# Both token tiles' attention scores back to back, then both causal masks, in four attention units

## The chip, the core and the metric

One core of a Trainium2 chip runs the whole kernel. The metric is the device time of one execution in microseconds (us). Below, TensorE is the matrix engine (PE in the profile, PEld for its weight loads), VectorE is DVE, ScalarE is ACT, GpSimd is POOL, and SP is the queue that issues most transfers. PSUM is the memory that TensorE writes its results to; it has eight banks here, `ps[:, 0]` to `ps[:, 7]`.

## What is computed

A two-layer decoder on 256 tokens of width 1024. Each layer is a mixer, a cross-attention to 256 memory tokens and a feed-forward part. What the change touches is the attention in the two mixers. Since there are 256 tokens and the blocks of the block attention have 256 keys, and the windows and the selection of the sparse attention reach all keys too, both come down to causal attention over the own 256 tokens, with a head width of 64:

```python
s_own = jnp.einsum('bhqd,bhkd->bhqk', qc, k_own) * scale
m_own = (pos_own[None, :] <= tq[:, None])[None, None]
p = masked_softmax(s_own, m_own).astype(v.dtype)
return jnp.einsum('bhqk,bhkd->bhqd', p, v_own)
```

Block attention (layer 0) has 12 heads. Sparse attention (layer 1) has 16 query heads in 4 groups, with a branch for selected blocks, a branch for the window and a branch over 15 compressed blocks. The feed-forward part is dense in layer 0 (width 2816) and picks 2 of 8 experts in layer 1 (width 3584 each).

## The kernel before

The five engines each run their own list of instructions, in the order in which the code writes them, and wait for each other through semaphores (`wait_ge`, `then_inc`). Nothing reorders the work: the order around the change is written out by hand, once for TensorE, once for ScalarE and once for VectorE.

Tokens are handled in two tiles, tt = 0 and tt = 1, of 128. Attention runs in **units** of four heads: units 0 to 2 are block attention (`moba_scores`, L1132), units 0 to 7 of sparse attention follow in layer 1 (`nsa_scores`, L1344; the order of calls is at L1378 to L1460). For each unit and tile:

- TensorE computes the scores of four heads (`scores`, matmuls at L960). Tile 0 needs 128 keys, tile 1 needs 256. A head has only 64 rows, so two heads lie in the two halves of the array's rows. Then it adds the causal mask with two bf16 matmuls over all 128 rows (L964) and signals `scores_ready`. The scores of tile 0 lie in banks 0 and 1, those of tile 1 in banks 2 and 3.
- VectorE takes the negated row maxima (`tops`, L2286) and signals `nmax_ready`.
- ScalarE takes the exponentials (`exps`, L1727), four instructions for four heads, and signals `probs_ready`.
- TensorE transposes the probabilities (`turn_probs`, L931), into bank 4, which ScalarE copies out (L1653), or bank 5, which VectorE copies out (L2188). A unit has three blocks to turn: k = 0 (tile 0) and k = 2 (tile 1, last keys) by bank 4, k = 1 (tile 1, first keys) by bank 5. Before a bank is written again TensorE waits in `bank_free` for its last copy.
- TensorE multiplies them with the values (`weighted`, L1010); VectorE normalises (L2316 and L2325).

The scores of unit a, tile tt, overwrite those of unit a - 1. Before them TensorE waits until the exponentials of the same tile of unit a - 1 are done:

```python
if a:
    pe.wait_ge(probs_ready, 2 * a - 1 + tt)
```

The waits on the other engines are in order too: ScalarE's list has the exponentials of both tiles of each unit, with copies in between (for block attention `exps(0, ...)` with `moba_q(2)` in between, then `exps(1, ...)` with the copy of a turned block in between). VectorE's list has `tops(1, True, between=weighted_pools)`: maxima of tile 0, then the scaling of the pooled channels (L2456), then the maxima of tile 1. In the block attention of unit 1 TensorE computes `pool_weights` (L1123) between the scores of the two tiles. In sparse attention, VectorE's list around the change reads nsa_top(1, 0), mlp_gelu, nsa_block(0), nsa_top(1, 1), and later nsa_top(2, 0), compressed, nsa_top(2, 1), nsa_block(1). `compressed` on TensorE (L1302, L1306) fills bank 5, and on VectorE (L2647, L2650) empties it.

Of the kernel before, what the change touches and what calls it, by code (L numbers as in the profile page):

```python
# [29 lines left out]
P = 128  # L30
D = 1024
S = 256
TT = S // P
# [87 lines left out]
def build(nc, x, mem, positions, norm_g, mem_g, final_g, w_in_ab, pool_w, pool_scale, w_out_ab,  # L121
# [4 lines left out]
    with ctx:  # L126
        def sb(name, shape, dt=F32):
            return ctx.enter_context(nc.sbuf_tensor(name, shape, dt))

        def sem(name):  # L130
            return ctx.enter_context(nc.semaphore(name))
# [12 lines left out]
        h = tokens.enter_context(nc.sbuf_tensor("h", [P, TT, D], F32))  # L144
# [3 lines left out]
        identb = sb("identb", [P, P], BF16)  # L148
        causal = sb("causal", [P, P], BF16)
# [101 lines left out]
        moba_qT = att[:, 0:1536].rearrange("p (i j s) -> p i j s", i=MOBA_UNITS, j=2)  # L251
        moba_kT = att[:, 3072:4608].rearrange("p (i j s) -> p i j s", i=MOBA_UNITS, j=2)
        nsa_probs = [att[:, 4608:6144], att[:, 3072:4608]]
        nsa_qT = att[:, 0:2048].rearrange("p (m j s) -> p m j s", m=4, j=2)
        nsa_kT = att[:, 2048:3072].rearrange("p (g b s) -> p g b s", g=2, b=2)
# [45 lines left out]
        ps = ctx.enter_context(nc.psum_tensor("ps", [P, 8, 512], F32))  # L301
# [11 lines left out]
        scores_ready, nmax_ready, probs_ready = sem("scores_ready"), sem("nmax_ready"), sem("probs_ready")  # L313
# [442 lines left out]
        def _(pe):  # L756
# [185 lines left out]

                return [u[:, tt, c:c + P] for c in cols for tt in range(TT)]

            def scores(q_of, k_of, is_causal, between=None, q_stands=None, tts=range(TT)):

                if 0 in tts:
                    scores.k += 1
                a = scores.k - 1
                for tt in tts:  # L950
                    if tt and between is not None:
                        between()
                    keys = P if is_causal and tt == 0 else S
                    if a:
                        pe.wait_ge(probs_ready, 2 * a - 1 + tt)
                    for j in range(2):
                        if tt == 0 and q_stands is not None:
                            q_stands(j)
                        for par in range(2):
                            mm = pe.matmul(ps[:, 2 * tt + par, j * keys:(j + 1) * keys], q_of(par, j)[:, tt * P:(tt + 1) * P],  # L960
                                           k_of(par, j)[:, 0:keys], start=(j == 0), stop=not is_causal, skip_group_check=True)
                    if is_causal:
                        for par in range(2):
                            mm = pe.matmul(ps[:, 2 * tt + par, 0:2 * keys].rearrange("p (h k) -> p h k", h=2)[:, :, keys - P:keys],  # L964
                                           identb[:, :], causal[:, :].unsqueeze(1).to_broadcast([P, 2, P]),
                                           start=False, stop=True, skip_group_check=True)
                    mm.then_inc(scores_ready, 1)
            scores.k = 0

            def turn_probs(a, buf, is_causal, between=None, only=None, last=False):  # L970
# [50 lines left out]
            def half_of(par):  # L1021
                return slice(par * DH, (par + 1) * DH)
# [9 lines left out]
            def cross(layer, fresh):  # L1032

                def q_stands(j):
                    pe.wait_ge(acc_free[j], acc.n[j])

                turned_q(fresh, second_k if layer == 0 else None)
                a = scores.k
                scores(lambda par, j: x_qT[half_of(par), j, :], lambda par, j: x_kT[layer][half_of(par), j, :], False,
                       q_stands=q_stands)  # L1040
                keep_going(6, 10)
# [58 lines left out]
            for pr in range(2):  # L1100
                for g in (2 * pr, 2 * pr + 1):
                    at = (g % 2) * DH
                    for st in range(TT):
                        mm = pe.matmul(ps[at:at + DH, 6, pr * S:(pr + 1) * S], u[:, st, g * DH:(g + 1) * DH], band[:, g, st, :],
                                       start=(st == 0), stop=(st == TT - 1), skip_group_check=True)
# [26 lines left out]
            def moba_scores(i, between=None):  # L1132
                pe.wait_ge(act_turn_done, i + 2)
                pe.wait_ge(dve_turn_done, i + 2)
                scores(lambda par, j: moba_qT[half_of(par), i, j, :], lambda par, j: moba_kT[half_of(par), i, j, :], True, between)

            def moba_weighted(i, tts=range(TT)):
                weighted(i, lambda k, c: home_block(MOBA_OTHER if i == 1 else None, k, c),
# [8 lines left out]
            moba_turn(1)  # L1147
            x_stands()
            moba_scores(0)
            moba_turn(2)  # L1150
            moba_scores(1, pool_weights)
            turn_probs(0, probs[0], True, only=TWO_BLOCKS)

            def first_rows():

                turn_probs(0, probs[0], True, only=LAST_BLOCK)
                moba_weighted(0, [0])

            moba_scores(2, first_rows)
            turn_probs(1, probs[1], True, only=TWO_BLOCKS)  # L1160
            pe.wait_ge(pooled_ready, 2)
# [64 lines left out]
            for b in range(4):  # L1226
                pe.matmul(ps[:, b, 0:2], zeros[:, 0:DH].bitcast(BF16), zeros[:, 0:1].bitcast(BF16), start=True, stop=False,
                          skip_group_check=True)
# [25 lines left out]
            for j, (c0, n) in enumerate(IN_C):  # L1254
# [3 lines left out]
                if j == 2:  # L1258
                    for tt in range(TT):
                        pe.wait_ge(acc_free[tt], acc.n[tt] - 2)  # L1260
                    for v, c0 in enumerate((KC0, VC0)):
                        for g in range(GROUPS):
                            for tt in range(TT):
                                for r in range(2):
                                    mm = pe.matmul(ps[r * DH:(r + 1) * DH, 4 + v, g * P + tt * DH:g * P + (tt + 1) * DH],
                                                   u[:, tt, c0 + g * DH:c0 + (g + 1) * DH], ident[:, r:P:2],
                                                   start=True, stop=True, skip_group_check=True)
# [28 lines left out]
            def compressed():  # L1296

                pe.wait_ge(hid_ready, 1)
                bank_free(dve_turn_full, dve_turn_done)
                for at in (0, DH):  # L1300
                    for kc in range(2):
                        pe.matmul(ps[at:at + DH, 5, 0:GROUPS * NCMP], w2[:, 0, kc, :], hidT[:, 0, kc, :],  # L1302
                                  start=(kc == 0), stop=(kc == 1))
                for p in range(2):
                    for kc in range(2):
                        mm = pe.matmul(ps[0:8 * NCMP, 5, (p + 1) * DH:(p + 2) * DH], hid_v[:, kc, p, :], w2[:, 1, kc, :],  # L1306
                                       start=(kc == 0), stop=(kc == 1))
                mm.then_inc(dve_turn_full, 1)
                t.next(dve_turn_full)
# [31 lines left out]

            nsa = scores.k

            def nsa_scores(a, tt):  # L1344

                p, hp, br = a // 4, a // 2 % 2, a % 2
                pe.wait_ge(act_turn_done, q_stand[2 * p + hp])
                pe.wait_ge(dve_turn_done, k_stand[p])
                scores(lambda par, j: nsa_qT[half_of(par), 2 * p + hp, j, :], lambda par, j: nsa_kT[half_of(par), p, br, :], True, tts=[tt])

            def nsa_weighted(a, tt):

                p, br = a // 4, a % 2
                if a == 0 and tt == 1:
                    pe.wait_ge(gelu_ready, 1)
                weighted(nsa + a, lambda k, c: home_block(NSA_OTHER if a in IN_OTHER else None, k, c),
                         lambda par, j, kc: v_heads[:, kc, 4 * br + 2 * p + par, :], True, tts=[tt])

            def nsa_probs_turn(a, k):
                turn_probs(nsa + a, nsa_probs[a % 2], True, only=slice(k, k + 1), last=a == 7)  # L1360
# [8 lines left out]
            def nsa_turn_q(m):  # L1369

                act_turn(pairs_of((m * 256, m * 256 + P)))
                q_stand[m] = t.value(act_turn_full)
# [9 lines left out]
            nsa_turn_k(1)  # L1382
            x_stands()
            nsa_scores(0, 0)
            hidden(range(7, 10))
            nsa_scores(0, 1)
            nsa_turn_q(3)
            hidden(range(10, 16))
            nsa_probs_turn(0, 0)
            nsa_scores(1, 0)  # L1390
            nsa_probs_turn(0, 1)
            nsa_probs_turn(0, 2)
            nsa_scores(1, 1)
            nsa_turn_q(1)
            nsa_weighted(0, 0)
            hidden_turn()
            nsa_weighted(0, 1)
            nsa_scores(2, 0)
            nsa_probs_turn(1, 0)
            compressed()  # L1400
            nsa_scores(2, 1)
            nsa_weighted(1, 0)
            nsa_probs_turn(1, 2)
            nsa_probs_turn(1, 1)
# [94 lines left out]
            for q in range(PARTS):  # L1499
                for tt in range(TT):  # L1500
                    if q == 0:
                        pe.wait_ge(first_sel_ready, tt + 1)
                    for k in (2 * q, 2 * q + 1):
                        mm = pe.matmul(ps[:, FIRST_BANKS[q], (k % 2) * P:(k % 2 + 1) * P], xs[:, tt, k * P:(k + 1) * P],
                                       first_sel[:, tt, :], start=(tt == k % 2 == 0), stop=(tt == TT - 1), skip_group_check=True)
# [136 lines left out]
        def _(sc_):  # L1642
# [318 lines left out]
            root()  # L1961
            high(MID_FIRST, 3)
            project_in(range(MID_FIRST, MID_FIRST + len(IN_C)), [n for _, n in IN_C], c_pieces)
            turned_block(qcT[2], scale=SCALE)
            turned_block(qcT[0], scale=SCALE)
# [210 lines left out]
        def _(ve):  # L2176
# [413 lines left out]
            step(ve.memset(kcmpT[:, :, :].rearrange("p m n -> p (m n)"), 0.0))  # L2590
            step(ve.memset(X[:, :, 1, GROUPS - 1, 15, :], 0.0))
            project_in(range(MID_FIRST, MID_FIRST + len(IN_C)), [n for _, n in IN_C], c_pieces, split_kv)
            def rotate_k(c0):

# [394 lines left out]
```

## Time and profile before

| | |
|---|---|
| median of 3 runs | 1506.23 us (1506.19 to 1507.39) |
| the profiled execution | 1506.24 us, of which the span of the core's work is 1504.4 us |
| TensorE busy | 1488.4 us, 99% of the span |
| VectorE, ScalarE busy | 1231.2 us (82%), 1074.5 us (71%) |
| block attention | about 90 to 115 us |
| sparse attention | about 415 to 487 us |

Times in the rows are microseconds from the start of the span. A row of the timeline gives the start, the time from there to the end of the last instruction of the row, the engine, the line, the operation with what it writes and reads, and how many instructions were merged. In brackets stands how long the engine sat idle before it and who ended that. Since matmuls are pipelined, the end of one overlaps the next; the distance between the starts of two rows is the better measure of what a group costs.

### The profile page before, as it was taken

How to read it: one execution, taken by the hardware profiler on the slowest of the kernel's cores; microseconds unless marked ns; L12 is line 12 of the kernel's file. 1: busy time of each engine (PE TensorE's matmuls, PEld its weight loads, DVE VectorE, ACT ScalarE, POOL GpSimd, SP SyncE). 2: the span in 40 equal slices, each digit the busy share in tenths (PEclk: the TensorE clock that was granted, in tenths of full speed). 3: DMA queues.
4: the chain of work that ended last, by engine and by line, in shares of the span. 5: the costliest groups of instructions: out<-in, count | busy, mean ns of one | idle time of the engine just before them, and what ended most of it. 6: DMA issues, size and time to landing. Idle time of an engine off the chain costs nothing.

```text
span 1504.4 us, 21138 instructions
## 1 busy us (share of the span) xinstructions
PE 1488.4 (99%) x7409; PEld 1229.4 (82%) x7409; DVE 1231.2 (82%) x1357; ACT 1074.5 (71%) x1324; POOL 65.0 (4%) x91
## 2 busy tenths in 40 slices
PE   9999999999999999999999999999999999999997
PEld 7888788888888888888888888888888888888885
DVE  5666655556668689999999999999999999999997
ACT  5666644445445578788888888888888888888886
POOL 6000000000000000200000000000000000000101
PEclk9999999999999999999999999999999999999999
DMA  9801656585531479999999999999999999999980
GB/s 346 333 0 57 225 173 207 205 312 197 168 113 35 162 255 399 341 413 411 376 369 398 375 377 390 378 370 377 391 379 367 396 381 360 407 376 363 404 326 29
DMA packets 203803, 448.98 MB, mean 298 GB/s; under 512 B 6714, under 2 KB 37540, under 8 KB 203684
## 3 DMA queue, kind: packets, MB, share of 16 engines
q1 hardware_dynamic: 199792, 432.19, 77.6%
q0 software_dynamic: 3664, 15.74, 2.7%
q8 instruction: 35, 0.57, 0.1%
q10 hardware_dynamic: 292, 0.31, 0.1%
q14 instruction: 20, 0.16, 0.0%
HBM read 442.45 MB, written 9.97 MB: 301 GB/s over the span
## 4 chain that ended last, share of the span: by engine, by line
PE 97%; DVE 1%; ACT 1%; issue 0%; POOLq 0%; POOL 0%; DVEq 0%; ACTq 0%
PE ps L1531 20%; PE ps L1536 20%; PE ps L1533 20%; PE ps L816 8%; PE ps L819 8%; PE ps L824 8%; PE ps L1010 2%; PE ps L931 2%; PE ps L1561 2%; PE ps L960 1%; PE ps L786 1%; PE ps L1284 1%; PE ps L964 0%; PE ps L893 0%; PE ps L1512 0%
## 5 line engine op out<-in xcount | busy, mean ns | idle before, releaser
L2884 DVE TENSOR_TENSOR w_lo<-ring,w_hi 128x1024 fp32r<-128x1024 f32 x672 | 810.9, 1223 | 55.4 <-ACT w_hi L2091 19.0
L2091 ACT ACTIVATE w_hi<-ring 128x1024 fp32r<-128x1024 f32 x672 | 711.5, 1061 | 170.4 <-PE ps L1536 170.2
L1531 PE MATMUL ps<-w_hi,x_hi 128*128 128x512 f32 x896 | 354.4, 396 | 0.0
L1533 PE MATMUL ps<-w_hi,x_lo 128*128 128x512 f32 x896 | 349.3, 390 | 0.0
L1536 PE MATMUL ps<-w_lo,x_hi 128*128 128x512 f32 x896 | 276.2, 389 | 0.4 <-DVE w_lo L2884 0.4
L2201 DVE TENSOR_TENSOR f_w_lo<-ring,f_w_hi 128x1024 fp32r<-128x1024 f32 (+1 forms) x139 | 169.0, 1223 | 114.3 <-ACT f_w_hi L1667 113.6
L1667 ACT ACTIVATE f_w_hi<-ring 128x1024 fp32r<-128x1024 f32 (+1 forms) x139 | 145.3, 1053 | 115.7 <-PE ps L824 115.2
L1536 PEld LDWEIGHTS ps<-w_lo,x_hi 128*128 128x128 f32 x896 | 168.1, 188 | 36.8 <-DVE w_lo L2884 0.8
L1533 PEld LDWEIGHTS ps<-w_hi,x_lo 128*128 128x128 f32 x896 | 168.4, 188 | 33.3
L1531 PEld LDWEIGHTS ps<-w_hi,x_hi 128*128 128x128 f32 x896 | 168.3, 188 | 33.4
L816 PE MATMUL ps<-f_w_hi,hT_hi 128*128 128x512 f32 (+2 forms) x448 | 172.2, 386 | 0.3 <-DVE hT_lo L2211 0.2
L1531 PE MATMUL ps<-w_hi,a_hi 128*128 128x512 f32 x440 | 171.9, 391 | 0.0
L1533 PE MATMUL ps<-w_hi,a_lo 128*128 128x512 f32 x440 | 171.3, 389 | 0.0
L819 PE MATMUL ps<-f_w_hi,hT_lo 128*128 128x512 f32 (+2 forms) x448 | 170.5, 383 | 0.0
L1536 PE MATMUL ps<-w_lo,a_hi 128*128 128x512 f32 x440 | 135.6, 389 | 0.0
L824 PE MATMUL ps<-f_w_lo,hT_hi 128*128 128x512 f32 (+2 forms) x448 | 116.5, 383 | 0.0
L816 PEld LDWEIGHTS ps<-f_w_hi,hT_hi 128*128 128x128 f32 x448 | 84.2, 188 | 17.9 <-issue 1.0
L819 PEld LDWEIGHTS ps<-f_w_hi,hT_lo 128*128 128x128 f32 x448 | 84.2, 188 | 15.8
L1536 PEld LDWEIGHTS ps<-w_lo,a_hi 128*128 128x128 f32 x440 | 82.6, 188 | 17.3
L1531 PEld LDWEIGHTS ps<-w_hi,a_hi 128*128 128x128 f32 x440 | 82.6, 188 | 16.9
L1533 PEld LDWEIGHTS ps<-w_hi,a_lo 128*128 128x128 f32 x440 | 82.6, 188 | 16.9
L824 PEld LDWEIGHTS ps<-f_w_lo,hT_hi 128*128 128x128 f32 x448 | 82.3, 188 | 16.1
(337 smaller groups left out, 1204.5 us busy)
## 6 DMA issues: line engine op xcount, KB each, us to landing
ring<-in_moe_w_gate SPq DMA_DIRECT2D x56, 2048.0 KB, 10.3
ring<-in_moe_w_up SPq DMA_DIRECT2D x56, 2048.0 KB, 10.3
ring<-in_moe_w_down SPq DMA_DIRECT2D x56, 2048.0 KB, 10.0
ring<-in_ffn_w_gate SPq DMA_DIRECT2D x11, 1024.0 KB, 5.3
ring<-in_ffn_w_up SPq DMA_DIRECT2D x11, 1024.0 KB, 7.5
ring<-in_ffn_w_down SPq DMA_DIRECT2D x11, 1024.0 KB, 5.1
ring<-in_w_in_ab SPq DMA_DIRECT2D x4, 2048.0 KB, 12.8
ring<-in_w_in_c SPq DMA_DIRECT2D x4, 2048.0 KB, 12.6
```

The source lines that it names most:

```text
L816: one = pe.matmul(out, hi, f_w_hi[:, st, at:at + n], start=start, stop=False, skip_group_check=True)
L819: pe.matmul(out, lo, f_w_hi[:, st, at:at + n], start=False, stop=False, skip_group_check=True)
L824: mm = pe.matmul(out, hi, f_w_lo[:, st, at:at + n], start=False, stop=stop, skip_group_check=True)
L931: mm = pe.transpose(ps[0:width, b, j * rows_:(j + 1) * rows_], blk, ident[0:rows_, 0:rows_])
L1010: mm = pe.matmul(ps[:, 6 + tt, c * DV:(c + 1) * DV], to(slot_of(is_causal, j), c), v_of(c // 2, c % 2, kc), start=(n == 0), stop=(n == len ...
L1531: pe.matmul(ps[:, bnk, :], hi, w_h, start=first_ and (bnk != part.open), stop=False, skip_group_check=True)
L1533: pe.matmul(ps[:, bnk, :], lo, w_h, start=False, stop=False, skip_group_check=True)
L1536: mm = pe.matmul(ps[:, bnk, :], hi, w_lo[:, st, at:at + 512], start=False, stop=last, skip_group_check=True)
L1667: sc_.activation(f_w_hi[:, high.k % F_STAGES, 0:width], ring[:, slot % RING, at:at + width], ACT.Copy).then_inc(f_hi_ready, 1)
L2091: sc_.activation(w_hi[:, high_e.k % STAGES, :], raw(slot, q), ACT.Copy).then_inc(hi_ready, 1)
L2201: ve.tensor_tensor(f_w_lo[:, st, 0:width], ring[:, slot % RING, at:at + width], f_w_hi[:, st, 0:width].bitcast(F32), ALU.subtract).then_in ...
L2884: ve.tensor_tensor(w_lo[:, st, :], raw(slot, q), w_hi[:, st, :].bitcast(F32), ALU.subtract).then_inc(lo_ready, 1)
```

## The change

`scores` gets an argument `masks_last`. With it, the score matmuls of both tiles are issued first, and then the masks of tile 0 and of tile 1, each with its `scores_ready`. Units 0 and 1 of block attention use it (there `pool_weights` stays between the scores of the two tiles), and units 1 and 2 of sparse attention, where the two calls of `nsa_scores` are merged into one at the place of the first.

```diff
-            def scores(q_of, k_of, is_causal, between=None, q_stands=None, tts=range(TT)):
+            def scores(q_of, k_of, is_causal, between=None, q_stands=None, tts=range(TT), masks_last=False):
+
+                def masks(tt, keys):
+
+                    for par in range(2):
+                        mm = pe.matmul(ps[:, 2 * tt + par, 0:2 * keys].rearrange("p (h k) -> p h k", h=2)[:, :, keys - P:keys],
+                                       identb[:, :], causal[:, :].unsqueeze(1).to_broadcast([P, 2, P]),
+                                       start=False, stop=True, skip_group_check=True)
+                    mm.then_inc(scores_ready, 1)
...
-                    if is_causal:
-                        for par in range(2):
-                            mm = pe.matmul(ps[:, 2 * tt + par, 0:2 * keys].rearrange("p (h k) -> p h k", h=2)[:, :, keys - P:keys],
-                                           identb[:, :], causal[:, :].unsqueeze(1).to_broadcast([P, 2, P]),
-                                           start=False, stop=True, skip_group_check=True)
-                    mm.then_inc(scores_ready, 1)
+                    if not is_causal:
+                        mm.then_inc(scores_ready, 1)
+                    elif not masks_last:
+                        masks(tt, keys)
+                if masks_last:
+                    masks(0, P)
+                    masks(1, S)
...
-                scores(lambda par, j: moba_qT[half_of(par), i, j, :], lambda par, j: moba_kT[half_of(par), i, j, :], True, between)
+                scores(lambda par, j: moba_qT[half_of(par), i, j, :], lambda par, j: moba_kT[half_of(par), i, j, :], True, between,
+                       masks_last=(i < 2))
...
             nsa_probs_turn(0, 0)
-            nsa_scores(1, 0)
+            nsa_scores(1, 0, 1)
             nsa_probs_turn(0, 1)
             nsa_probs_turn(0, 2)
-            nsa_scores(1, 1)
             nsa_turn_q(1)
             nsa_weighted(0, 0)
             hidden_turn()
             nsa_weighted(0, 1)
-            nsa_scores(2, 0)
+            nsa_scores(2, 0, 1)
             nsa_probs_turn(1, 0)
             compressed()
-            nsa_scores(2, 1)
             nsa_weighted(1, 0)
             nsa_probs_turn(1, 2)
             nsa_probs_turn(1, 1)
```

The lists of ScalarE and VectorE are not changed.

## Rows read from the trace of the kernel before

**Rows 1.** The page: busy time of each engine, and the chain that ended last.
```profile
PE 1488.4 (99%) x7409; PEld 1229.4 (82%) x7409; DVE 1231.2 (82%) x1357; ACT 1074.5 (71%) x1324; POOL 65.0 (4%) x91
...
PE 97%; DVE 1%; ACT 1%; issue 0%; POOLq 0%; POOL 0%; DVEq 0%; ACTq 0%
```

**Rows 2.** Stretches: bounds, length, busy time of each engine (instructions), PEclk (granted TensorE clock), DMA, GB/s.
```profile
92.80:105.00 12.20, 12.14 (x107) 9.00 (x106) 8.48 (x13) 9.84 (x26) 0.00 (x0) 1.00 0.01 1
...
1485.00:1490.00 5.00, 4.24 (x21) 3.09 (x20) 4.53 (x5) 3.96 (x5) 0.00 (x0) 1.00 0.02 5
...
1500.00:1504.40 4.40, 0.00 (x0) 0.00 (x0) 0.66 (x1) 0.45 (x1) 1.00 (x1) 0.55 0.62 238
```

**Rows 3.** Timeline, block attention, unit 0 (start, us, engine, line, operation, xcount).
```profile
92.99 0.72 PE L960 MATMUL ps<-att 64*128 64x128 f32 x8
...
93.64 0.39 PE L964 MATMUL ps<-causal,identb 128*128 128x256 bf16 x2
...
93.96 1.13 PE L960 MATMUL ps<-att 64*128 64x256 f32 x8
94.06 0.69 DVE L2286 TENSOR_REDUCE nmax<-ps 128x4 f32<-128x512 f32 x1 [0.28 <-PE ps L964]
94.79 1.14 ACT L1727 ACTIVATE att<-ps,nmax 128x128 f32<-128x128 f32 x4 [0.34 <-DVE nmax L2286]
...
95.02 0.39 PE L964 MATMUL ps<-causal,identb 128*128 128x256 bf16 x2
...
95.25 1.04 PE L931 MATMUL ps<-ident,u 128*128 128x128 f32 x8
95.45 1.23 DVE L2286 TENSOR_REDUCE nmax<-ps 128x4 f32<-128x1024 f32 x1 [0.70 <-PE ps L964]
...
96.71 2.60 ACT L1727 ACTIVATE att<-ps,nmax 128x256 f32<-128x256 f32 x8 [0.23 <-DVE nmax L2286]
```

**Rows 4.** Timeline, block attention, from the scores of unit 1, tile 1.
```profile
98.32 0.88 DVE L2456 TENSOR_SCALAR u<-ps,small 128x256 f32<-128x256 f32 x2 [0.33 <-PE ps L1123]
...
98.33 1.13 PE L960 MATMUL ps<-att 64*128 64x256 f32 x8
...
99.63 1.04 PE L931 MATMUL ps<-ident,att 128*128 128x128 f32 x8
...
100.60 0.71 PE L960 MATMUL ps<-att 64*128 64x128 f32 x8
...
101.09 1.56 ACT L1727 ACTIVATE att<-ps,nmax 128x256 f32<-128x256 f32 x4 [0.23 <-DVE nmax L2286]
...
102.84 1.13 PE L960 MATMUL ps<-att 64*128 64x256 f32 x8
```

**Rows 5.** Timeline, sparse attention, around the scores of unit 1.
```profile
426.98 0.71 PE L960 MATMUL ps<-att 64*128 64x128 f32 x8
...
427.86 1.04 PE L931 MATMUL ps<-ident,att 128*128 128x128 f32 x8
...
428.93 0.60 ACT L1653 ACTIVATE band<-ps 128x512 f32<-128x512 f32 x1 [0.70 <-PE ps L931]
...
430.12 0.60 PE L931 MATMUL ps<-ident,u 128*128 128x128 f32 x4
```

**Rows 6.** Timeline, sparse attention, from the second scores of unit 2.
```profile
433.45 0.71 PE L960 MATMUL ps<-att 64*128 64x128 f32 x8
...
435.24 1.05 PE L1306 MATMUL ps<-w,kvm 128*120 128x64 f32 x8
...
436.33 0.39 DVE L2647 COPY kcmpT<-ps 64x30 f32<-64x30 f32 x2 [0.91 <-PE ps L1306]
...
438.27 1.23 DVE L2286 TENSOR_REDUCE nmax<-ps 128x4 f32<-128x1024 f32 x1 [0.24 <-DVE h L2650]
438.36 1.04 PE L931 MATMUL ps<-ident,att 128*128 128x128 f32 x8
...
439.33 0.71 PE L960 MATMUL ps<-att 64*128 64x128 f32 x8
```

More of the change, by code:

```diff
@@ L1342, in _, with nsa_scores @@
             nsa = scores.k
-            def nsa_scores(a, tt):
+            def nsa_scores(a, *tts):
                 p, hp, br = a // 4, a // 2 % 2, a % 2
@@ L1348, in nsa_scores @@
                 pe.wait_ge(dve_turn_done, k_stand[p])
-                scores(lambda par, j: nsa_qT[half_of(par), 2 * p + hp, j, :], lambda par, j: nsa_kT[half_of(par), p, br, :], True, tts=[tt])
+                scores(lambda par, j: nsa_qT[half_of(par), 2 * p + hp, j, :], lambda par, j: nsa_kT[half_of(par), p, br, :], True, tts=tts,
+                       masks_last=(len(tts) == TT))
             def nsa_weighted(a, tt):
```

## The prediction, made before the changed kernel was run

> **What bounds the kernel now.** First the page: TensorE is busy for 1488.4 of 1504.4 us and carries 97% of the chain that ended last [rows 1]. So a gain or a stall counts where it lands in TensorE's list, and after the attention nothing stands ready to absorb a delay: VectorE and ScalarE (82% and 71% busy) feed TensorE in step with it, and a shift of TensorE shifts them too. Second, the busy time by stretch: while block attention runs through its first two units TensorE is busy 12.14 of 12.20 us, at the full granted clock (1.00), while ScalarE is busy 9.84 us [rows 2]. That is the point to hold on to: TensorE is full there only because its scores arrive just early enough to keep ScalarE going. Third, the timeline of these units, for the distance between starts, which is what a group costs TensorE, and for who waits for whom.
>
> **What the change saves.** In unit 0 the scores of tile 0 start at 92.99, their mask at 93.64, the scores of tile 1 at 93.96, their mask at 95.02, the next transposes at 95.25 [rows 3]. From scores to mask is 0.65 for 128 keys and 1.06 for 256, so 128 more keys cost 0.41, and 0.24 of either is the passage from half-array scores to full-array masks. From a mask to scores is 0.32, to transposes only 0.23, so the way back costs 0.09. The pair costs 0.65 + 0.32 + 1.06 + 0.23 = 2.26. With both scores first it costs 0.41 + 1.06 + 2 x 0.23 = 1.93. **The saving is 0.33 us a unit**, 1.3 us for four units, if nothing waits. Nothing is added or removed in number, and no transfer moves. In unit 1 of block attention `pool_weights` stands between the scores; it changes from being entered after a mask to being entered after scores, both with a passage of a tenth or two, and the wait behind it (below, over 0.3) covers that.
>
> The Trainium skill says the same of the passage: a change of tiling mode drains TensorE, not so a change of tile within one mode (TensorEngine Tiling (Array Packing), Key Properties). The trace's 0.24 and 0.09 agree. By that rule alone the time would be the first rival's.
>
> **What the change delays, block attention.** The mask of tile 0 now comes after the scores of tile 1, and VectorE, ScalarE and the next unit's scores hang on it. I carry the times of rows 3 and 4 forward.
> - Unit 0. First mask at 92.99 + 0.41 + 1.06 = 94.46 (was 93.64). Maxima start 0.42 after it and exponentials 0.73 after these [rows 3]: 95.61 (was 94.79). They end 1.14 later, at 96.75. TensorE, having saved 0.33, is through its eight transposes at 94.92 + 0.97 = 95.89 (0.97 is 99.63 to 100.60 [rows 4]) and waits with the scores of unit 1, tile 0, until 96.80: a stall of 0.9. Before, they were not held up.
> - ScalarE: four 128-key exponentials keep it 2.60 - 1.56 = 1.04 [rows 3, 4], then comes the copy of `moba_q(2)`, as long as the copies of sparse attention, 0.60, with a tenth of overlap [rows 5], so the exponentials of tile 1 start at 97.14 (was 96.71) and end at 98.70. The scores of unit 1, tile 1, were already waiting for exactly these: they started at 98.33, right behind the end of the fourth of the eight exponentials of rows 3 (96.71 + 1.56 = 98.27). Now 98.75, 0.42 later.
> - Unit 1 is where it bites. Its first mask used to be out before that wait, so that ScalarE ran its exponentials straight on (x8 in rows 3). Now the mask stands behind it: 98.75 + 1.06 = 99.81, maxima 100.23, exponentials of tile 0 100.96 to 102.10. ScalarE has nothing to do from 98.6 to 101. The scores of unit 2, tile 0, need these exponentials: 102.15, against 100.60 before [rows 4], and against 100.27 + 0.97 = 101.24 by TensorE's own work. A stall of 0.9.
> - VectorE has to do maxima, pooled channels and maxima in one go: 100.23 + 0.6 + 0.8 (the 0.69 and 0.88 of rows 3 and 4 less their overlap of a tenth) = 101.63. The exponentials of tile 1 start 1.26 after that (95.45 to 96.71 [rows 3]), at 102.89 (was 101.09), and end at 104.45. So the scores of unit 2, tile 1, start at 104.50. Before: 102.84 [rows 4]. From there TensorE's list is as before and it was dense. **Block attention: +1.66 us.**
>
> **Sparse attention, unit 1.** Here the scores of tile 1 don't wait: their exponentials are long done. Scores from 426.98, masks at 428.45 and 428.68, the eight transposes of blocks 1 and 2 from 428.91 (were at 427.86 [rows 5]), ended at 429.78. But the scores of tile 1 used to stand between block 2, which goes through bank 4, and `nsa_turn_q(1)`, through bank 4 as well. That was the cover for ScalarE's copy. The copy starts 1.07 after the transposes (427.86 to 428.93 [rows 5]), so at 429.98, lasts 0.60, and with 0.05 of hand-over the next transposes start at 430.63. Before: 430.12. The stall of 0.85 eats the saving of 0.33: +0.51.
>
> **Sparse attention, unit 2.** The scores start at 433.45 + 0.51 = 433.96. In the row of before, 1.79 lay between them and L1306 of `compressed` [rows 6]. Without mask (0.65 + 0.23) and with both scores and masks (1.93) it is 2.84: 436.80. VectorE starts 1.09 behind that to empty bank 5, and its next maxima come 1.94 later [rows 6]: 439.83, was 438.27. TensorE by its own work would be at its pair of transposes at 433.96 + (438.36 - 433.45) - 0.33 = 438.54, at the second of them, which goes through bank 5, at 438.98. In the old order the bank was free just before 438.27, half a microsecond early, with the scores of tile 1 as cover. Now it is free at about 439.75, and the next scores, 0.53 behind, start at 440.34. Before: 439.33. **Sparse attention in all: +1.01 us.** What is next late is VectorE, 1.56 behind its old times with the maxima of tile 1 of unit 2; its idle time in the following 4 us (it waits 0.6 for `cmp_scores`) takes up the difference, by my sum to within 0.05.
>
> **Sum.** 1.66 + 1.01 = 2.67 us on the profiled execution's 1506.24 (the median of the runs is 1506.23): **1508.9 us**, that is 0.18% slower. A measurement of this kernel tells about 0.2% (3.0 us) from no change, so this counts as the same, close to the border. The savings of 1.3 us are in it already; the stalls are about 4.
>
> **The rivals.**
> - **Only the passages count**, that is, ScalarE and VectorE have more room than I see: -0.33 x 4, 1504.9 us. For it: 97% of the chain is TensorE [rows 1]. Against it: the scores of unit 1, tile 1, waited for ScalarE already [rows 3, 4]. Chance 0.07.
> - **Only block attention pays.** The bank waits of sparse attention are shorter than I think, and its two units keep their 0.66: 1506.24 + 1.66 - 0.66 = 1507.2 us. For it: ScalarE's copy could start earlier if it needed less than the 1.07 of rows 5. Against it: the cover taken away is a full 1.3 us and both banks are at once reused. Chance 0.13.
> - **VectorE doesn't catch up: slower by over 0.2%.** The place is `nsa_top(2, 1)` behind `compressed`. VectorE is 1.56 late there, TensorE 1.01. Its copy out of bank 5 after these maxima and `cmp_scores`, which needs the bank, meet to within 0.05 in my sum. From there every further lateness of VectorE is TensorE's; if all of its 1.56 comes through, sparse attention pays 1.56 and the total is 1506.24 + 3.22 = 1509.5 us. It passes 0.2% from a further 0.34. Against it: rows of before show VectorE idle in between. Chance 0.2.
> - **The clock falls.** The array would work at the lower of its levels, 1.2 GHz, for a while, since it now idles twice for 0.9 us within 6 us. For it: behind the last matmul the granted clock is 0.55 on average over the last 4.4 us. Against it: with 4.24 of 5 us busy, which holds an idle piece of the same size, it stays 1.00 [rows 2]. If 5 us of work went at half speed, it would take 5 us more: 1508.9 + 5 = 1513.9 us. Chance 0.05.
> - That the change doesn't do what it says I count out: the order of TensorE's list is the program's.
>
> **How the numbers follow.** My forecast has 0.55. Its own range is 1508.2 to 1509.6: six hand-overs of a tenth each could be off. Beyond the border of 1509.25 lie the third rival, the clock, and a small part (0.07) of the forecast's range: slower 0.32. Faster by over 0.2% (below 1503.2) is beyond even the whole saving: 0.01. The rest, 0.67, is the same. The range takes in the second and third rivals and something for the sum of both: 1506.8 to 1510.6 leaves out the first rival, the clock and a tenth of the others.
>
> **What would show it.** Right: the scores of unit 2, tile 1, of block attention about 1.7 us later, and that of the project behind it too; ScalarE idle for over 2 us before the exponentials of unit 1, tile 0; waits of TensorE for ScalarE of nearly 1 us at the scores (L960) twice; in sparse attention one wait of 0.8 at the transposes for ScalarE's copy and one of about the same for VectorE's bank 5; the third unit's scores there shifted by 2.7 in all. Wrong: TensorE's rows in these stretches without waits, or a shift that shrinks again before the end, or a granted clock under 1.00.

## The result and the profile after

| | before | after |
|---|---|---|
| median of 20 runs each | 1506.63 us (1506.04 to 1507.39) | 1509.78 us (1508.96 to 1510.15) |
| ratio | | 1.0020, 95% interval 1.0013 to 1.0026 |
| span of the profiled execution | 1504.4 us | 1507.8 us |

The medians differ by 3.15 us, 0.21%, and the interval lies above 1: the changed kernel is slower, if only by a little. The forecast was 1508.9 us. The measured time is 0.9 us above it: inside the full range (1506.8 to 1510.6), 0.2 us above the forecast's own narrower range (1508.2 to 1509.6), and just past its border of 0.2%, 1509.25. Of the 0.9 us, 0.4 is that the forecast started from 1506.24 us, while the median before over 20 runs is 1506.63.

The page and the stretch of block attention come first, in the form of [rows 1] and [rows 2].

```profile
PE 1488.1 (99%) x7405; PEld 1229.8 (82%) x7409; DVE 1230.5 (82%) x1357; ACT 1074.3 (71%) x1324; POOL 72.1 (5%) x91
...
92.80:105.00 12.20, 10.16 (x92) 7.77 (x90) 6.95 (x11) 8.17 (x21) 0.00 (x0) 1.00 0.01 1
```

TensorE's busy time is that of before, 1488 us: what was added is waiting. Between 92.8 and 105.0 us, block attention's first two units, it was busy for 12.14 us and is now busy for 10.16 us. The granted clock is still 1.00.

The waits of TensorE over the whole span, of which three are new (waiter, releaser, total us, times, longest). The one for `hT` was there before, the same 0.9 us:

```profile
PE ps L968 <- ACT att L1736: 1.9, 2, 1.0
PE ps L931 <- ACT hT L1736: 0.9, 2, 0.4
...
PE ps L931 <- ACT band L1662: 0.7, 1, 0.7
...
PE ps L931 <- DVEq L2662: 0.6, 1, 0.6
```

TensorE now waits 1.9 us in two places for the exponentials of block attention, 0.7 us for ScalarE's copy out of bank 4 and 0.6 us for VectorE in front of bank 5. That is 3.2 us by the profile's count of idle time. It leaves short waits out and takes a modelled end for each matmul, so the shifts below are taken from starts. By starts the two waits in block attention are 1.02 us each, and those in sparse attention 0.86 and 0.76 us. Lines have moved: L968 is the scores matmul (L960 before), L950 the mask (L964), L1736 the exponentials (L1727), L1662 ScalarE's copy (L1653), L2295 the maxima (L2286).

Block attention, the timeline of units 0 and 1, to be laid beside [rows 3] and [rows 4]:

```profile
92.36 1.19 PE L931 MATMUL ps<-ident,u 128*128 128x128 f32 x8 [0.25 <-ACT att L1662]
93.48 1.58 PE L968 MATMUL ps<-att 64*128 64x128 f32 x16
94.99 0.61 PE L950 MATMUL ps<-causal,identb 128*128 128x256 bf16 x4
95.44 1.04 PE L931 MATMUL ps<-ident,u 128*128 128x128 f32 x8
97.43 0.71 PE L968 MATMUL ps<-att 64*128 64x128 f32 x8 [0.96 <-ACT att L1736]
98.07 1.08 PE L1132 MATMUL ps<-u,pw 64*64 64x256 f32 x8
99.28 1.13 PE L968 MATMUL ps<-att 64*128 64x256 f32 x8
100.35 0.61 PE L950 MATMUL ps<-causal,identb 128*128 128x256 bf16 x4
...
102.79 0.72 PE L968 MATMUL ps<-att 64*128 64x128 f32 x8 [0.96 <-ACT att L1736]
...
105.04 1.13 PE L968 MATMUL ps<-att 64*128 64x256 f32 x8
```

The sixteen scores matmuls of unit 0 stand in one row now, and both masks in one. From 93.48 to 95.44 is 1.96 us; before it was 95.25 - 92.99 = 2.26. So 0.30 us is saved, by leaving out one passage between array forms in each direction. Then come the two waits of 0.96 us. ScalarE's rows of the same stretch say where they are from:

```profile
96.15 1.14 ACT L1736 ACTIVATE att<-ps,nmax 128x128 f32<-128x128 f32 x4 [1.20 <-DVE nmax L2295]
...
97.64 1.59 ACT L1736 ACTIVATE att<-ps,nmax 128x256 f32<-128x256 f32 x4
101.50 1.14 ACT L1736 ACTIVATE att<-ps,nmax 128x128 f32<-128x128 f32 x4 [2.27 <-DVE nmax L2295]
```

Before, eight exponentials ran on in one row [rows 3]: those of unit 0, tile 1, and of unit 1, tile 0. Now they are torn apart, with 2.27 us of idle time between, ended by VectorE's maxima, which had to wait for a mask at 100.35.

**How shifts are read.** The start-up of a run differs by nearly a microsecond from run to run, whatever the kernel: the first matmul on weights starts at 8.54 us before, at 9.02 after, and between 8.31 and 9.25 in the runs below. So the times of two traces can't be laid side by side. I take distances inside a stage. For block attention from the second group of transposes to the scores of unit 2, tile 1: before from 91.87 (the same row as the first above, 92.36) to 102.84, 10.97 us; after 105.04 - 92.36 = 12.68 us, which is **1.71 more**. For sparse attention from the scores of unit 0, tile 0, to those of unit 5, tile 0: 453.06 - 419.29 = 33.77 us before, 456.49 - 421.54 = 34.95 us after, **1.18 more**. The two make 2.89 of the 3.15 us of the medians. The profiled pair differs by 3.4 us in span, of which 0.48 is start-up (9.02 - 8.54).

The ends of these distances and the groups around the two waits of sparse attention, before and then after:

```profile
91.87 1.19 PE L931 MATMUL ps<-ident,u 128*128 128x128 f32 x8 [0.25 <-ACT att L1653]
...
419.29 0.72 PE L960 MATMUL ps<-att 64*128 64x128 f32 x8
...
453.06 0.72 PE L960 MATMUL ps<-att 64*128 64x128 f32 x8
```

```profile
421.54 0.72 PE L968 MATMUL ps<-att 64*128 64x128 f32 x8
...
431.19 1.04 PE L931 MATMUL ps<-ident,att 128*128 128x128 f32 x8
432.92 0.66 PE L931 MATMUL ps<-ident,u 128*128 128x128 f32 x4 [0.69 <-ACT band L1662]
...
440.96 0.61 PE L931 MATMUL ps<-ident,att 128*128 128x128 f32 x4
442.16 0.63 PE L931 MATMUL ps<-ident,att 128*128 128x128 f32 x4 [0.59 <-DVEq L2662]
...
456.49 0.72 PE L968 MATMUL ps<-att 64*128 64x128 f32 x8
```

### The profile page after: what moved, and what is told of

Same layout as the page of the kernel before. It is cut to its first block, busy times and chain, and to the rows that moved or that the text cites. A ratio compares the mean times of both kernels' runs of the same rounds, so it can differ in the third digit from the quotient of the medians.

```text
span 1507.8 us, 21132 instructions
## 1 busy us (share of the span) xinstructions
PE 1488.1 (99%) x7405; PEld 1229.8 (82%) x7409; DVE 1230.5 (82%) x1357; ACT 1074.3 (71%) x1324; POOL 72.1 (5%) x91
## 4 chain that ended last, share of the span: by engine, by line
PE 96%; DVE 2%; ACT 1%; issue 0%; POOLq 0%; POOL 0%; DVEq 0%; ACTq 0%
PE ps L1540 20%; PE ps L1545 20%; PE ps L1542 20%; PE ps L816 8%; PE ps L819 8%; PE ps L824 8%; PE ps L1019 2%; PE ps L931 2%; PE ps L1570 2%; PE ps L968 1%; PE ps L786 1%; PE ps L1294 1%; PE ps L950 0%; PE ps L893 0%; PE ps L1521 0%
```

## Experiments

The time of a single run is given with the median of the kernel before on the same chip. With a spread of about 1 us from run to run such a time tells little; there the distances in the trace decide, and each of them comes from one trace. In a stage that a kernel leaves as it was, these distances repeat to 0.01 us.

### Block attention alone

```diff
-            nsa_scores(1, 0, 1)
+            nsa_scores(1, 0)
             nsa_probs_turn(0, 1)
             nsa_probs_turn(0, 2)
+            nsa_scores(1, 1)
...
-            nsa_scores(2, 0, 1)
+            nsa_scores(2, 0)
             nsa_probs_turn(1, 0)
             compressed()
+            nsa_scores(2, 1)
```

> The change in block attention alone (units 0 and 1); sparse attention as before. Theory (cover lost): +1.7 us, 1.66 by the forecast and 1.71 in the changed kernel's rows, seen as a later start of everything behind the scores of unit 2, tile 1. Rival (only passages count): 0.66 us faster. Rival (the two halves of the change disturb each other only together): no change.

Median 1508.65 us against 1506.83, ratio 1.0012 (1.0003 to 1.0021). The distance in block attention is 105.08 - 92.39 = 12.69 us, +1.72. That in sparse attention is 33.77 us, +0.00. From the first of these groups to the scores of unit 0 in sparse attention it is 421.59 - 92.39 = 329.20 us against 419.29 - 91.87 = 327.42 before, +1.78: the delay of block attention passes through everything between without shrinking.

### Sparse attention alone

```diff
-                       masks_last=(i < 2))
+                       masks_last=(False))
```

> The change in sparse attention alone (units 1 and 2); block attention as before. Theory: +1.0 to +1.2 us, in two waits of TensorE at the transposes, 0.7 us for ScalarE's copy out of bank 4 and 0.6 us for VectorE's work on bank 5, shortened by twice the 0.33 us saved; together with the block-only kernel it gives the whole change, 2.9 us. Rival (only passages count): 0.66 us faster.

Median 1507.81 us against 1506.83, ratio 1.0008 (0.9999 to 1.0017). Block attention 10.98 us, +0.01; sparse attention 34.96 us, +1.19. The two halves add up: 1.72 + 1.19 = 2.91, against 1.71 + 1.18 together. None of the rivals of the two runs holds.

### Unit 0 of block attention alone

```diff
-                       masks_last=(i < 2))
+                       masks_last=(i == 0))
```

(and sparse attention as before)

> Both scores first in unit 0 of block attention alone. Theory: the exponentials of tile 1 come 0.4 us later, and with them the scores of unit 1, tile 1, and all behind them: +0.4 us, and no wait of ScalarE before the exponentials of unit 1, tile 0. Rival: the saved passages win where no mask stands behind a wait, -0.33 us.

One run, 1507.7 us against 1506.83. The distance is 104.15 - 92.59 = 11.56 us, **+0.59** where 0.4 was expected.

```profile
97.66 0.72 PE L968 MATMUL ps<-att 64*128 64x128 f32 x8 [0.96 <-ACT att L1738]
...
98.63 1.08 PE L1132 MATMUL ps<-u,pw 64*64 64x256 f32 x8
99.64 1.13 PE L968 MATMUL ps<-att 64*128 64x256 f32 x8
```

The wait of 0.96 us is the one for the first exponentials. Behind it TensorE has scores, mask and `pool_weights`, 1.98 us, before the scores of tile 1. So these were not held up by the exponentials, as I had assumed, but by TensorE's own list behind the first wait. ScalarE's eight exponentials are in one row again (97.87, 2.74 us), so the tear of above is not from unit 0. The rival, a gain where no mask stands behind a wait, is false: the mask of tile 0 is late even where it waits for nothing but the scores in front of it.

### Unit 1 of block attention alone

```diff
-                       masks_last=(i < 2))
+                       masks_last=(i == 1))
```

(and sparse attention as before)

> Both scores first in unit 1 of block attention alone. Theory: this is where most is lost, since the mask of tile 0 stands behind a wait for ScalarE: the exponentials of unit 1, tile 0, start about 2.3 us after those before them end, the scores of unit 2, tile 1, come 1.24 us later: +1.2 us. Rival (unit 0's delay is what counts and unit 1 only passes it on): at most 0, with the 0.33 us saved.

One run, 1507.87 us against 1506.83. The distance is 104.32 - 92.11 = 12.21 us, **+1.24**, as forecast. TensorE, then ScalarE:

```profile
98.57 1.13 PE L968 MATMUL ps<-att 64*128 64x256 f32 x8 [0.39 <-ACT att L1738]
99.64 0.61 PE L950 MATMUL ps<-causal,identb 128*128 128x256 bf16 x4
...
102.08 0.71 PE L968 MATMUL ps<-att 64*128 64x128 f32 x8 [0.96 <-ACT att L1738]
```

```profile
96.95 1.57 ACT L1738 ACTIVATE att<-ps,nmax 128x256 f32<-128x256 f32 x4 [0.23 <-DVE nmax L2297]
100.79 1.14 ACT L1738 ACTIVATE att<-ps,nmax 128x128 f32<-128x128 f32 x4 [2.28 <-DVE nmax L2297]
```

Here is the whole tear, 2.28 us, with unit 0 untouched. The scores of tile 1 wait for the exponentials (0.39 us), and the mask of tile 0, which needs nothing of this, stands behind them. Unit 1 carries the larger part. The two units alone make 0.59 + 1.24 = 1.83 us, 0.12 more than together.

What then sets the start of the scores of unit 2, tile 1? Two paths end there within 0.01 us of each other. TensorE's own list takes 2.24 us from the scores of tile 0 (100.60 to 102.84 before, 102.08 to 104.32 here), and the exponentials of unit 1, tile 1, which run behind three pieces of VectorE's work, end at 104.27. In the forecast the second path ended 0.11 us behind the first (104.50 against 102.15 + 2.24).

### Unit 1 of sparse attention alone, and with the transposes moved

The first of the two keeps block attention and unit 2 of sparse attention as before.

> The merged scores in unit 1 of sparse attention alone. Theory: +0.5 us, all of it in one wait of 0.7 to 0.85 us before the transposes of nsa_turn_q(1), which write bank 4 right behind the block that ScalarE is still to copy out. Rival (the bank is not it, the later masks are): +0.5 us as well; the run with the transposes moved tells them apart.

One run, 1506.52 us against 1506.95 (within the spread of start-up). The distance is 453.69 - 419.31 = 34.38 us, **+0.61**, with one wait:

```profile
428.97 1.04 PE L931 MATMUL ps<-ident,att 128*128 128x128 f32 x8
430.69 0.66 PE L931 MATMUL ps<-ident,u 128*128 128x128 f32 x4 [0.69 <-ACT band L1663]
```

The second moves these transposes (`nsa_turn_q(1)`):

```diff
             nsa_scores(1, 0, 1)
             nsa_probs_turn(0, 1)
             nsa_probs_turn(0, 2)
-            nsa_turn_q(1)
             nsa_weighted(0, 0)
+            nsa_turn_q(1)
```

> As the kernel with unit 1 of sparse attention alone, but nsa_turn_q(1) moved behind nsa_weighted(0, 0), whose eight matmuls (0.84 us) now cover ScalarE's copy out of bank 4. Theory (the cover of the bank is all there was): the wait goes and the saved passages remain, -0.3 us against the kernel before. Rival (the later mask of tile 0 delays the exponentials of unit 1): +0.5 us as without the move.

Median 1506.40 us against 1506.95, ratio 0.9997 (0.9988 to 1.0007). The distance is 453.56 - 420.04 = 33.52 us, **-0.25**, and no wait for ScalarE's copy is left among TensorE's waits. So the mask of tile 0, which comes just as late in both, costs nothing here; it was the bank alone, and the passages saved are a true gain once it is covered.

```profile
427.73 1.58 PE L968 MATMUL ps<-att 64*128 64x128 f32 x16
...
430.56 1.00 PE L1019 MATMUL ps<-u,band 128*128 128x65 f32 x8
431.42 0.66 PE L931 MATMUL ps<-ident,u 128*128 128x128 f32 x4
431.91 0.38 PE L931 MATMUL ps<-ident,kvm 128*128 128x128 f32 x2
```

From the scores to the group behind all transposes of their unit it is 430.56 - 427.73 = 2.83 us, 0.31 less than before (430.12 - 426.98 = 3.14). The moved transposes then give 0.07 back: they start 0.02 us later than the products need, and take 0.49 us where they took 0.44.

### Unit 2 of sparse attention alone, and with the transposes moved

(block attention and unit 1 of sparse attention as before)

> The merged scores in unit 2 of sparse attention alone. Theory: +0.5 to +0.6 us in one wait before the transposes of block 1, which write bank 5 while VectorE still empties it of compressed. Rival (unit 2 only inherits a lateness of unit 1): -0.3 us.

One run, 1507.66 us against 1506.95. The distance is 454.43 - 420.08 = 34.35 us, **+0.58**, with one wait, on bank 5:

```profile
438.90 0.60 PE L931 MATMUL ps<-ident,att 128*128 128x128 f32 x4
440.10 0.63 PE L931 MATMUL ps<-ident,att 128*128 128x128 f32 x4 [0.59 <-DVEq L2663]
```

Unit 2 inherits nothing from unit 1: 0.61 + 0.58 = 1.19, as both together. Then the second of these transposes moved back by one group:

```diff
             nsa_probs_turn(1, 2)
-            nsa_probs_turn(1, 1)
             nsa_scores(3, 0)
+            nsa_probs_turn(1, 1)
```

> As the kernel with unit 2 of sparse attention alone, but the transposes of block 1 (bank 5) moved behind the scores of unit 3, tile 0, which gives the bank its cover back. Theory A (VectorE's list itself is late, since compressed holds up the maxima of tile 1): the wait moves to cmp_scores, which needs VectorE's next copy out of bank 5, and the total stays at +0.5 us. Theory B (only the bank's cover was missing): -0.3 us.

One run, 1507.54 us against 1506.95. The distance is 454.35 - 420.00 = 34.35 us, **+0.58**, the same. TensorE, then VectorE:

```profile
440.24 0.60 PE L931 MATMUL ps<-ident,att 128*128 128x128 f32 x4
440.67 0.60 PE L931 MATMUL ps<-ident,u 128*128 128x128 f32 x4
442.03 0.41 PE L1327 MATMUL ps<-hT,kcmpT 128*32 128x256 f32 x2 [0.76 <-DVE band L2198]
```

```profile
438.53 1.29 DVE L2660 TENSOR_TENSOR h<-ps,of_head 120x512 f32<-120x512 f32 x2
440.06 1.22 DVE L2296 TENSOR_REDUCE nmax<-ps 128x4 f32<-128x1024 f32 x1 [0.24 <-DVE h L2660]
441.20 0.68 DVE L2198 COPY band<-ps 128x512 f32<-128x512 f32 x1
```

The transposes don't wait any more, but `cmp_scores` (L1327) does, 0.76 us, for VectorE's next copy. It starts at the same distance as without the move: 442.03 - 420.00 here, 442.11 - 420.08 there. Theory A holds: in unit 2 the bank was only the first place where VectorE's lateness shows. VectorE does the maxima of tile 1 behind `compressed`, in the order of its list, and `compressed` now comes behind both scores instead of between them. Covering one wait of it uncovers the next at the same price.

### A version that keeps the gain: the mask of tile 0 ahead of its scores

For units 0 and 1 of block attention and unit 1 of sparse attention, with `nsa_turn_q(1)` moved as above; unit 2 of sparse attention as before.

```diff
-                def masks(tt, keys):
+                def masks(tt, keys, ahead=False):
...
-                                       start=False, stop=True, skip_group_check=True)
-                    mm.then_inc(scores_ready, 1)
+                                       start=ahead, stop=not ahead, skip_group_check=True)
+                    if not ahead:
+                        mm.then_inc(scores_ready, 1)
...
+                    ahead = masks_last and tt == 0
+                    if ahead:
+                        masks(0, P, ahead=True)
                     for j in range(2):
...
                             mm = pe.matmul(ps[:, 2 * tt + par, j * keys:(j + 1) * keys], q_of(par, j)[:, tt * P:(tt + 1) * P],
-                                           k_of(par, j)[:, 0:keys], start=(j == 0), stop=not is_causal, skip_group_check=True)
+                                           k_of(par, j)[:, 0:keys], start=(j == 0 and not ahead), stop=not is_causal or ahead,
+                                           skip_group_check=True)
-                    if not is_causal:
+                    if not is_causal or ahead:
                         mm.then_inc(scores_ready, 1)
...
                 if masks_last:
-                    masks(0, P)
                     masks(1, S)
```

The mask opens the accumulation, the scores are added to it. Coming from transposes, TensorE is in the full-array form already, so that the mask of tile 0 needs no passage of its own (in sparse attention four transposes take 0.49 us to it, 426.57 to 427.06, where before they took 0.58 to the scores, 426.40 to 426.98), and VectorE gets tile 0 as soon as its scores are done.

> A version that keeps the saved passages and gives back what they cost: in units 0 and 1 of block attention and unit 1 of sparse attention the mask of tile 0 is written first, its scores are added to it and signalled at once, then come the scores of tile 1 and their mask; nsa_turn_q(1) stands behind nsa_weighted(0, 0); unit 2 of sparse attention is as before. Theory (what cost time was that tile 0 had to wait for tile 1, and the bank): no new wait of TensorE, about -0.33 us in block attention (unit 1's own saving goes into its wait for ScalarE) and -0.33 us in sparse attention, -0.65 us in all against the kernel before. Rival (any change of this tight order costs): slower than before.

Median 1506.32 us against 1506.80, ratio 0.9996 (0.9987 to 1.0005): not to be told from the kernel before by the time. By the rows it is ahead in both stages: block attention 102.94 - 92.27 = 10.67 us, **-0.30**, sparse attention 452.98 - 419.46 = 33.52 us, **-0.25**. Together that is 0.55 us where 0.65 was expected. The -0.25 in sparse attention is the same as with the masks last and the transposes moved, so there the mask ahead adds nothing; in block attention, where ScalarE waits for tile 0, it makes the difference between -0.30 and +1.71.

```profile
93.30 0.38 PE L950 MATMUL ps<-causal,identb 128*128 128x256 bf16 x2
93.61 1.58 PE L972 MATMUL ps<-att 64*128 64x128 f32 x16
95.13 0.39 PE L950 MATMUL ps<-causal,identb 128*128 128x256 bf16 x2
95.36 1.04 PE L931 MATMUL ps<-ident,u 128*128 128x128 f32 x8
```

```profile
95.10 1.14 ACT L1741 ACTIVATE att<-ps,nmax 128x128 f32<-128x128 f32 x4 [0.24 <-DVE nmax L2300]
...
96.81 2.60 ACT L1741 ACTIVATE att<-ps,nmax 128x256 f32<-128x256 f32 x8
```

The first exponentials start 2.83 us after the second group of transposes (95.10 - 92.27); before it was 94.79 - 91.87 = 2.92, after the change 96.15 - 92.36 = 3.79. The eight exponentials are in one row again. So by the rows this order costs nothing, and the rival is false.

## Why the prediction was right, and where it was off

The mechanisms and the places were those forecast. Set against the forecast's own clock (in block attention the traces are 0.49 apart, 92.36 - 91.87):

| step | forecast | after, less 0.49 |
|---|---|---|
| unit 0, first exponentials | 95.61 | 95.66 |
| unit 1, scores of tile 0 | 96.80 | 96.94 |
| unit 1, scores of tile 1 | 98.75 | 98.79 |
| unit 1, exponentials of tile 0 | 100.96 | 101.01 |
| unit 2, scores of tile 0 | 102.15 | 102.30 |
| unit 2, scores of tile 1 | 104.50 | 104.55 |

- **The saving.** 0.33 us a unit was forecast. 0.30 is measured in unit 0 of block attention, where both stand side by side, and in unit 1 of sparse attention 0.31 for the groups themselves, of which the stage keeps 0.25. In unit 1 of block attention it is far less than the 0.33 forecast: `pool_weights` has a form of its own (64*64), and from the scores to it takes 0.64 us (97.43 to 98.07), as long as from the scores to the mask. With unit 1 alone, scores to transposes took 100.08 - 96.46 = 3.62 us, 3.16 without the wait in it, against 3.28 before (where nothing waits, `pool_weights` takes 1.01 us to the scores, 98.63 to 99.64 with unit 0 alone): 0.12 saved. As forecast, a wait covers this, but it was 0.2 us and not over 0.3. Scores and masks also differ in type (fp32, bf16), but the type alone costs nothing: four fp32 transposes take 0.49 us to a bf16 mask of the same form (426.57 to 427.06, mask ahead) and 0.49 to fp32 transposes (431.42 to 431.91, transposes moved). The Trainium skill states that a change of tiling mode drains TensorE (TensorEngine Tiling (Array Packing), Key Properties). The traces agree in that time is lost where the form changes, 0.24 and 0.09 us. The time by that rule alone, about 1505, did not come, since the waits cost far more.
- **Block attention.** Forecast +1.66, measured +1.71. The split by unit had an error that cancels by luck: I put the 0.42 of unit 0 down to the later exponentials, while alone it costs 0.59, by TensorE's own list behind the first wait. Together with unit 1 that doesn't show, because there the mask has left this stretch.
- **Sparse attention.** Forecast +1.01 (0.51 and 0.50), measured +1.18 to 1.19 (0.61 and 0.58). In unit 1 two small terms are missing from the sum. The first group behind the wait took 0.49 us to the next (432.92 to 433.41), where it took 0.44 before (430.12 to 430.56), and from the two scores to the masks it took 0.05 more than I had summed (1.52 for 1.47, 429.23 to 430.75). The wait itself came as forecast, 0.86 us by starts against 0.85. In block attention the forecast's hand-over of 0.05 us was too small as well: behind the exponentials of 128 keys it took 0.15 (102.79 against 101.50 + 1.14).
- **Does VectorE catch up?** The third rival, with 0.2, had it that all of the 1.56 us lateness comes through. It didn't: the stage lost 1.18, not 1.56. But its mechanism is real: the run with the transposes moved shows VectorE's list as the bound of unit 2, and the changed kernel's own rows give the same account. VectorE's copy out of bank 5, then `cmp_scores`, which waits for it, before and after:

```profile
439.44 0.69 DVE L2188 COPY band<-ps 128x512 f32<-128x512 f32 x1
440.74 0.41 PE L1317 MATMUL ps<-hT,kcmpT 128*32 128x256 f32 x2
```

```profile
443.34 0.68 DVE L2197 COPY band<-ps 128x512 f32<-128x512 f32 x1
444.17 0.41 PE L1327 MATMUL ps<-hT,kcmpT 128*32 128x256 f32 x2
```

Counted from the scores of unit 0, the copy is 1.65 us late (21.80 against 20.15). Before, `cmp_scores` started 0.61 us after its end, now 0.15. The slack of 0.46 us is used up, and 1.18 us comes through. The forecast named the bank as the cause and VectorE as next late; nearer the truth is VectorE as the cause, and the bank as where it is met. The time alone would have misled here: 1509.78 us is nearer to this rival's 1509.5 than to the forecast.
- **The clock.** It stayed at 1.00 through two idle pieces of 0.96 us within 6 us (the row of the stretch above), so the fourth rival is out.
- **The sum.** Forecast +2.67, +2.89 by the rows and +3.15 by the medians. The remaining 0.26 us of the medians isn't explained; it is less than the spread of the runs, 1.2 us. In the profiled pair nothing is missing: without the start-up the spans differ by 2.9 us.

## What to carry to other kernels

Grouping operations by the array's form saves a passage each, but what counts is when the first consumer gets its input. Where a consumer is waiting for the first tile, move what finishes it in front of the wait or the work that the tile doesn't need: group by putting the mask ahead of the first scores, not behind the last. And before a group is moved out of a list, look at what it stood between: here two uses of one bank, and two pieces of work of another engine in its fixed order.

## What the runs showed of the hardware

- From half-array fp32 scores to full-array bf16 masks about 0.2 us passes beyond the work, on the way back about 0.1; between fp32 and bf16 in the same form no such time is seen. In unit 0 the pair of tiles went from 2.26 us to 1.96 us.
- The hand-over from ScalarE to a waiting matmul isn't one figure: 0.14 to 0.15 us behind the end of the exponentials of 128 keys (97.43 behind 96.15 + 1.14, 102.79 behind 101.50 + 1.14), but 0.05 behind those of 256 keys (98.57 behind 96.95 + 1.57, with unit 1 alone). The waits were 0.96 and 0.39 us long, but the length is not what decides: with the mask ahead it is 0.15 too, behind a wait of under 0.2 us (the mask of unit 1 at 96.39, behind 95.10 + 1.14), and behind ScalarE's copy it is 0.05 after a wait of 0.86 (432.92 behind 432.27 + 0.60). What does decide stays open.
- The start-up varies by 0.94 us between single executions of kernels with the same start (first matmul on weights at 8.31 to 9.25 us). The part behind the scores of unit 5 in sparse attention, the same instructions in all kernels, varies too: to the end of the span it is 1050.9 to 1051.4 us. How much of the 1 us spread of the runs is which isn't known.
